# Reordering the weight splits of a two-layer attention trunk on eight cores: three chunks a unit ahead, and some work at the layers' ends

## The chip, the cores and the metric

The kernel runs on the eight cores of one Trainium2 chip. Each core writes one block of 128 rows of the output and computes all that this block needs by itself; the cores don't talk to each other. The metric is the device time in microseconds (us) of the slowest core. Engine names in the profile: PE is TensorE's matmul, PEld its weight load, DVE is VectorE, ACT is ScalarE, POOL is GpSimd, SP is the engine whose queue issues the DMAs.

## What is computed

The reference has two layers over a sequence of 1024 rows of width 1024. Cut to what matters:

```python
# layer 0: differential causal attention, 8 heads with two sub-heads of 64 each
u = rms_norm(h, g) * (1 + scale) + shift          # scale, shift, gate: silu(c) @ ada_w + ada_b
q, k, v, z = split(u @ a_w_in, 4)
q, k = rms_norm(q, gq), rms_norm(k, gk)            # per sub-head
p = softmax(q @ k.T * d**-0.5 - slope * dist)      # causal, one for each sub-head
o = rms_norm((p0 - lam * p1) @ v, gs) * (1 - lambda_init) * silu(z)
h = h + gate * (o @ a_w_out)
# shared keys and values of the second layer, from h
k_s, v_s = split(ukv @ w_kv, 2)
# layer 1: attention over a window of 128, 16 query heads on 2 key heads, with sinks
q, z = split(u @ b_w_in, 2)
o = window_attention(rms_norm(q), k_s, v_s, sinks) * silu(z)
h = h + gate * (o @ b_w_out)
```

## The kernel before, in words

**Units and chunks.** The first layer's input weights are worked through in eight units, one per head. A unit has eight chunks of 128 x 512 values. `project(u, i, chunks)` (from line 617) multiplies row tile i (of eight) with the chunks of unit u. Every product is made of three matmuls (`three`, lines 613 to 615): high part by high part, high by low, low by high. So each chunk is split into a high half, rounded by ScalarE (`split_high`, line 1009, executed at 1012), and a low half, the difference, made by VectorE or GpSimd (`split_low`, line 433, executed at 436). A unit 8 holds the weights of the first layer's output (`out_a`).

**Where chunks live.** The halves stand in a ring of eleven slots (`slot_free`, line 401): the first three chunks of the next unit fit beside the eight of this one, and its fourth needs the first chunk of this unit to be used for the last time, in `project(u, 7)`. The raw chunks come by DMA into four buffers; `load_w` (line 443) waits until the low half of the chunk four before is made. All DMAs are issued by SP in one order, written out by hand, and among the chunk loads stand loads of `ada_w` (`load_ada`, line 473) into two buffers, each of which waits for the block two before to be used by `later_modulation` (line 1471, executed at 1452), VectorE's modulation blocks.

**Names used below.** c0 to c7 are the eight chunks of the unit that comes next. In the loops' own terms c0 is `k + 8` where u is the running unit and k = 8u, and in the loop of the next unit the same chunk is its `k`; so `k + 13` in one pass and `k + 5` in the next are both c5.

**A pass.** Each engine has its own order, written out by hand. In the pass of unit u, head h = u - 1 is attended to while unit u is projected. TensorE: the first scores of head h, `project(u, 0)`, then `turn_keys(2h + 1)` (lines 644 to 652), the second half of the keys, then further projections with scores (667, 668), turns of the weights (677) and products (686) between them; near the end `turn_queries(u)`, `project(u, 6)`, `turn_keys(2u)`, `project(u, 7)`. The keys go the way PE turn, ACT high part (1056, 1057), DVE low part (1510, 1511), then scores. Before a turn, VectorE sums squares (`group_sums`, 1482, 1484), ScalarE makes roots (1042, 1044), and VectorE refines and applies them (`group_norm`, 1443 to 1499). `masked_max` (1534) adds the mask to scores in PSUM and takes the maximum; `combine` (1551) subtracts the two sub-heads' weights.

In the pass before the change, VectorE ends with the low part of the keys, c3, the modulation block 7; the next begins with two masked maxima, c5, sums, c7, norm. GpSimd makes c0, c2, c4 and c6, after the mask's halving for the next head (`halve`, line 562). ScalarE makes c0, c1 and c2 in the last third of the pass.

**The end of layer 0.** After unit 7 come the last head's scores and the output products `out_a(t, half, heads)` for two row tiles t and two halves of columns, with `turn_keys(15)`, `turn_weights`, `turn_last_out(t)`, `gate_as_rows` and `turn_rows(0)` between them. Half of the output weights come as four paired loads (`raw_out`).

**The second layer.** `project_b` makes queries, `keys_values` the shared keys and values, `project_gates(bank, half)` (lines 876 to 878) the gates; `turn_b_queries(1)` and the turn of the keys stand between the two halves of the gates, and `b_scores` follows. VectorE copies the gate's columns (`gcol`, line 1924) before its first `b_masked_max`.

```python
def split_low(eng, k):
    eng.wait_ge(w_high[k % 2], k // 2 + 1)
    eng.tensor_tensor(w_lo[:, w_slot(k), :], raw_chunk(k), w_hi[:, w_slot(k), :].bitcast(F32),
                      ALU.subtract).then_inc(w_low[k % 2], 1)
```

Of the kernel before, what the change touches and what calls it, by code (L numbers as in the profile page):

```python
# [22 lines left out]
P = 128  # L23
SEQ = 1024
D = 1024
KD = D // P
# [19 lines left out]
ADA_UNIT = 8  # L46
# [3 lines left out]
M_A_GATE, M_KV_SHIFT, M_KV_SCALE, M_B_SHIFT, M_B_SCALE, M_B_GATE = range(ADA0, 64, KD)  # L50
# [57 lines left out]
def build(nc, x_rows, par, par_rows, dist_a, dist_b, ada_w, w_all, w_b, w_kv, out):  # L108
    ctx = ExitStack()
    with ctx:  # L110
# [331 lines left out]
        def _(sp):  # L442
# [64 lines left out]
            for u in range(1, A_HEADS):  # L507
                k = 8 * (u + 1)
                for c in range(4):
                    load_w(k + c)  # L510
                if u == 1:

                    load_w(k + 4)
                    load_w(k + 5)
                    load_w(k + 6)
                    for i in range(2):
                        load_ada(2, i)
                else:
                    for i in range(2, ADA_UNIT - 1):
                        load_ada(u, i)  # L520
                    load_w(k + 4)
                    load_ada(u, ADA_UNIT - 1)
                    load_w(k + 5)
                    if u + 1 < A_HEADS:
                        load_ada(u + 1, 0)
                    load_w(k + 6)
                    load_w(k + 7)
                    if u + 1 < A_HEADS:
                        load_ada(u + 1, 1)
                if u == 1:  # L530
                    load_w(k + 7)
# [20 lines left out]
        def _(pool):  # L552
# [29 lines left out]
            for u in range(1, A_HEADS):  # L582
                gate_clamp(u)
                gate_silu(u)
                if u == 1:

                    pool.wait_ge(w_low[0], KD + 1)
                    split_low(pool, 2 * KD + 2)
                else:
                    halve(u)  # L590

                    pool.wait_ge(w_low[0], 4 * (u + 1))
                    for k in range(8 * (u + 1), 8 * (u + 2), 2):
                        split_low(pool, k)

            for k in range(OUT_PAIRED, OUT_PAIRED + KD, 2):
# [12 lines left out]
        def _(pe):  # L609
# [224 lines left out]
            out_a(0, 1, range(3, 5))  # L834
            weigh(h, 0)
            turn_weights(h, 1)
            out_a(0, 1, range(5, 6))
            turn_last_out(0)
            pe.wait_ge(gate_cols, 1)
            pe.wait_ge(a_copied, 2 * A_HEADS)  # L840
            gate_as_rows(range(KD)).then_inc(gate_rows, 1)
            out_a(0, 1, range(6, h))
            pe.wait_ge(o_split, A_HEADS)
            for half in range(2):
                out_a(0, half, (h,)).then_inc(y_mm, 1)
            weigh(h, 1)
            out_a(1, 1, range(0, 4))

            def turn_rows(t):

# [35 lines left out]

            turn_rows(0)
            turn_last_out(1)
            out_a(1, 1, range(4, h))
            pe.wait_ge(o_split, A_HEADS + 1)  # L890
            for half in range(2):
                out_a(1, half, (h,)).then_inc(y_mm, 1)
# [21 lines left out]

            turn_b_queries(0)
            pe.wait_ge(ub_low, 1)
            project_gates(0, 0)
            turn_b_queries(1)
            pe.wait_ge(b_normed, 3)
            for t in range(2):  # L920
                mm = pe.transpose(ps[:, 2, t * P:(t + 1) * P], kn_b[:, t, :], ident[:, :])
            mm.then_inc(b_turned, 1)
            S_BANK = (4, 6)

            def b_scores(g):
# [82 lines left out]
        def _(act):  # L1008
# [92 lines left out]
            def out_high(h):  # L1101
                act.wait_ge(o_turned, h + 1)
                act.activation(oT_hi[:, h, :], ps[:, B_OUT, 2 * P:FW], ACT.Identity, scale=prm[:, C_SUB:C_SUB + 1]).then_inc(o_high, 1)
# [128 lines left out]
            for u in range(2, A_HEADS):  # L1232
                h, k = u - 1, 8 * u
                if u > 2:
                    copy_out(u - 1, NT - 1)
                    squares(2 * h + 1)
                    split_high(k + 7)
                    roots(2 * h + 1)
                copy_out(u, 0)
                keys_high(2 * h + 1)  # L1240
                out_high(h - 1)
                exps(h, 0)
                copy_out(u, 1)
                copy_out(u, 2)
                weights_out(h, 0)
                exps(h, 1)
                copy_out(u, 3)
                squares(2 * u)
                gate(u)
                out_squares(h, 0)  # L1250
                roots(2 * u)
                copy_out(u, 4)
                weights_out(h, 1)
                split_high(k + 8)
                copy_out(u, 5)
                out_squares(h, 1)
                queries_high(u)
                split_high(k + 9)
                out_roots(h)
                split_high(k + 10)  # L1260
                copy_out(u, 6)
                keys_high(2 * u)
                for j in range(11, 15):
                    split_high(k + j)
# [3 lines left out]
            squares(2 * h + 1)  # L1268
            roots(2 * h + 1)
            split_high(k + 7)  # L1270
            for j in range(8, 10):
                split_high(k + j)
            keys_high(2 * h + 1)
            split_high(k + 10)
            out_high(h - 1)
            for j in range(11, 14):
                split_high(k + j)
            exps(h, 0)
# [160 lines left out]
        def _(dve):  # L1439
# [260 lines left out]
            for u in range(2, A_HEADS):  # L1700
                h, k = u - 1, 8 * u
                for s in range(2):
                    masked_max(h, 0, 0, s)
                if u > 2:
                    split_low(dve, k + 5)
                    group_sums(2 * h + 1)
                    split_low(dve, k + 7)
                    group_norm(2 * h + 1)
                later_modulation(u, 0)
                keys_low(2 * h + 1)  # L1710
                out_low(h - 1)
                later_modulation(u, 1)
                for s in range(2):
                    masked_max(h, 0, 1, s)
                later_modulation(u, 2)
                masked_max(h, 1, 0, 0)
                combine(h, 0)
                masked_max(h, 1, 0, 1)
                later_modulation(u, 3)
                for s in range(2):  # L1720
                    masked_max(h, 1, 1, s)
                later_modulation(u, 4)
                combine(h, 1)
                group_sums(2 * u)
                later_modulation(u, 5)
                group_norm(2 * u)
                later_modulation(u, 6)
                queries_low(u)
                split_low(dve, k + 9)
                out_variance(h)  # L1730
                out_norm(h)
                keys_low(2 * u)
                split_low(dve, k + 11)
                later_modulation(u, 7)

            h, k = A_HEADS - 1, 8 * A_HEADS
            for s in range(2):
                masked_max(h, 0, 0, s)
            split_low(dve, k + 5)
            group_sums(2 * h + 1)  # L1740
            group_norm(2 * h + 1)
            split_low(dve, k + 7)
# [1 line left out]
            for s in range(2):  # L1744
                masked_max(h, 1, 0, s)
            keys_low(2 * h + 1)
            split_low(dve, k + 9)
            out_low(h - 1)
            for s in range(2):
                masked_max(h, 0, 1, s)  # L1750
            for s in range(2):
# [169 lines left out]
            for p in range(4, KD):  # L1921
                gates_low(p)

            dve.tensor_copy(gcol[:, :, :], mod[:, M_B_GATE:M_B_GATE + KD].unsqueeze(2).to_broadcast([P, KD, P])).then_inc(gate_cols, 1)
            dve.wait_ge(bias_b_done, 1)
            b_masked_max(0)
            b_clamp(0)
            b_masked_max(1)
            b_sink_logits(0)
            b_masked_max(2)  # L1930
            b_masked_max(3)
            b_sink_logits(1)
# [95 lines left out]
```

## Time and profile before

| what | us |
|---|---|
| time before, median of 3 runs (lowest to highest) | 457.62 (456.47 to 458.34) |
| the profiled execution's own time | 457.1 |
| its span on core 0, the slowest | 454.1 |
| spans of the eight cores | 449.0 to 454.1 |
| PE busy on core 0 | 429.1 (94%) |
| DVE busy | 351.1 (77%) |
| ACT busy | 264.3 (58%) |
| POOL busy | 78.6 (17%) |

The span runs from a core's first to its last instruction; the time holds 3.0 us more. The rows further down are from that execution, of core 0 where nothing else is said. In a timeline a row is: start in us, length in us, engine, line, operation, what it writes and reads, and in brackets how long the engine idled before it and what ended that. Matmuls are pipelined, so successive rows of PE overlap.

### The profile page before, as it was taken

The numbers are of one execution on the slowest core, as the hardware profiler recorded it, in microseconds if no ns is written. First come the engines' busy times: TensorE is split into PE (matmuls) and PEld (weight loads), VectorE is DVE, ScalarE is ACT, GpSimd is POOL, SyncE is SP. The second block draws the span as 40 slices with busy tenths as digits, with TensorE's granted clock in tenths as the row PEclk, the third lists the DMA queues.
The fourth block names the chain that finished last, engine by engine and source line by source line (L and its number), as shares of the span: only waits on it lengthen the run. The fifth ranks groups of instructions, "written<-read, shape, count | busy, mean of one in ns | idle before, by whom it ended". The sixth has DMA issues, their size and how long they took to land.

```text
span 454.1 us, 7666 instructions; the slowest of 8 cores (449.0 to 454.1 us)
## 1 busy us (share of the span) xinstructions
PE 429.1 (94%) x2728; PEld 370.6 (82%) x2728; DVE 351.1 (77%) x753; ACT 264.3 (58%) x614; POOL 78.6 (17%) x80
## 2 busy tenths in 40 slices
PE   5799899999999999999999999998999899998996
PEld 3788788998899799789969978996998686486862
DVE  1579995878997988989798898979868766587542
ACT  5777766665465474646547454654745847574730
POOL 0000042020023103303210330321033360000110
PEclk9999999999999999999999999999999899999999
DMA  8999982154435743752765376367406947719201
GB/s 200 314 321 340 315 232 61 25 137 113 147 94 162 209 154 105 188 205 94 169 205 157 99 201 193 94 167 205 140 24 156 316 166 211 287 58 276 95 0 46
DMA packets 28261, 75.85 MB, mean 167 GB/s; under 512 B 3008, under 2 KB 3264, under 8 KB 27968
## 3 DMA queue, kind: packets, MB, share of 16 engines
q1 hardware_dynamic: 28224, 75.37, 56.0%
q8 instruction: 21, 0.34, 0.3%
q14 instruction: 16, 0.13, 0.1%
HBM read 74.84 MB, written 0.52 MB: 166 GB/s over the span
## 4 chain that ended last, share of the span: by engine, by line
PE 68%; DVE 19%; ACT 5%; DMA 3%; issue 3%; SPq 1%; DVEq 0%; ACTq 0%
PE ps L613 12%; PE ps L615 12%; PE ps L614 12%; PE ps L869 6%; PE ps L686 6%; DVE w_lo L436 5%; DMA ada<-ada_w 3%; PE ps L667 3%; PE ps L677 3%; PE ps L668 3%; DVE adabuf L1452 2%; DVE ada L1452 2%; DVE e L1534 2%; PE ps L955 2%; PE ps L883 2%
## 5 line engine op out<-in xcount | busy, mean ns | idle before, releaser
L613 PE MATMUL ps<-w_hi,u_hi 128*128 128x256 f32 (+1 forms) x512 | 163.6, 320 | 5.3 <-DVE w_lo L436 3.1
L615 PE MATMUL ps<-w_hi,u_lo 128*128 128x256 f32 (+1 forms) x512 | 158.8, 310 | 0.0
L614 PE MATMUL ps<-w_lo,u_hi 128*128 128x256 f32 (+1 forms) x512 | 158.7, 310 | 0.0
L613 PEld LDWEIGHTS ps<-w_hi,u_hi 128*128 128x128 f32 x512 | 97.6, 191 | 14.9 <-DVE w_lo L436 6.1
L614 PEld LDWEIGHTS ps<-w_lo,u_hi 128*128 128x128 f32 x512 | 97.6, 191 | 5.6 <-issue 0.5
L615 PEld LDWEIGHTS ps<-w_hi,u_lo 128*128 128x128 f32 x512 | 97.4, 190 | 5.4
L1452 DVE CUSTOM_DVE_ANT_0 adabuf<-adabuf,c_silu,prm 128x1024 f32<-128x1024 f32 x52 | 82.0, 1579 | 0.0
L1064 ACT ACTIVATE e<-e,negm 128x1024 f32<-128x1024 f32 (+1 forms) x31 | 33.8, 1093 | 27.2 <-DVE negm L1534 27.2
L1012 ACT ACTIVATE w_hi<-raw 128x512 fp32r<-128x512 f32 x68 | 40.9, 622 | 14.7 <-DMA raw<-w_all 14.5
L436 POOL TENSOR_TENSOR w_lo<-raw,w_hi 128x512 fp32r<-128x512 f32 x27 | 37.8, 1401 | 62.3 <-ACT w_hi L1012 62.3
L1030 ACT ACTIVATE st<-ps 128x256 f32<-128x256 f32 x64 | 24.2, 387 | 29.7 <-PE ps L615 29.4
L436 DVE TENSOR_TENSOR w_lo<-raw,w_hi 128x512 fp32r<-128x512 f32 x41 | 35.9, 883 | 0.6 <-ACT w_hi L1012 0.3
L667 PE MATMUL ps<-kk,qst 128*128 128x512 f32 (+1 forms) x64 | 26.2, 410 | 2.4 <-issue 1.9
L686 PE MATMUL ps<-st,aT 128*128 128x128 f32 x226 | 27.7, 275 | 0.0
L686 PEld LDWEIGHTS ps<-st,aT 128*128 128x128 f32 x226 | 26.6, 192 | 0.2 <-ACT aT L1073 0.2
L668 PE MATMUL ps<-kk,qst 128*128 128x512 f32 (+1 forms) x64 | 25.0, 390 | 0.0
L1534 DVE CUSTOM_DVE_ANT_0 e<-ps,bias,negm 128x512 f32<-128x512 f32 x31 | 22.1, 748 | 2.9 <-PE ps L668 2.6
L1534 DVE CUSTOM_DVE_ANT_0 e<-ps,bias 128x512 f32<-128x512 f32 (+1 forms) x31 | 18.8, 625 | 4.6 <-PE ps L668 3.2
L1510 DVE TENSOR_TENSOR kk<-ps,kk 64x512 fp32r<-64x512 f32 x16 | 10.9, 684 | 14.2 <-ACT kk L1057 14.1
L566 POOL TENSOR_SCALAR ez<-ez 128x256 f32<-128x256 f32 x8 | 3.4, 426 | 99.0 <-ACT st L1030 99.0
L1551 DVE SCALAR_TENSOR_TENSOR e<-e,ratio 128x1024 f32<-128x1024 f32 (+1 forms) x15 | 19.3, 1289 | 0.5
L737 PE MATMUL ps<-x_diag,x_row 128*128 128x128 f32 x128 | 15.8, 280 | 3.7 <-DVE x_diag L1586 2.8
(254 smaller groups left out, 729.7 us busy)
## 6 DMA issues: line engine op xcount, KB each, us to landing
adabuf<-ada_w SPq DMA_DIRECT2D x52, 512.0 KB, 4.7
raw<-w_all SPq DMA_DIRECT2D x68, 256.0 KB, 4.4
wb_ring<-w_b SPq DMA_DIRECT2D x15, 512.0 KB, 11.3
ada<-ada_w SPq DMA_DIRECT2D x12, 512.0 KB, 13.5
x_row<-x_rows SPq DMA_DIRECT2D x8, 512.0 KB, 10.4
raw_out<-w_all SPq DMA_DIRECT2D x4, 512.0 KB, 7.9
raw<-w_b SPq DMA_DIRECT2D x3, 512.0 KB, 12.2
wb_u<-w_b SPq DMA_DIRECT2D x3, 512.0 KB, 16.7
```

The lines of the kernel that those rows point to most:

```text
L436: eng.tensor_tensor(w_lo[:, w_slot(k), :], raw_chunk(k), w_hi[:, w_slot(k), :].bitcast(F32), ALU.subtract).then_inc(w_low[k % 2], 1)
L613: pe.matmul(o, s_hi, w_hi[:, s, t], start=start, stop=False)
L614: pe.matmul(o, s_hi, w_lo[:, s, t], start=False, stop=False)
L615: return pe.matmul(o, s_lo, w_hi[:, s, t], start=False, stop=stop)
L667: pe.matmul(o, qst[:, 0, 2 * t + s, :], kk[:, s, lo:hi], start=True, stop=False)
L668: mm = pe.matmul(o, qst[:, 1, 2 * t + s, :], kk[:, s, lo:hi], start=False, stop=True)
L686: mm = pe.matmul(weighed_out(h, t), turned_weights(h, t)[:, j * P:(j + 1) * P], st[:, V0 + NT * (h % 2) + j, :], start=(j == t), stop=(j = ...
L869: mm = pe.matmul(ps[:, bank, :], rows[:, c, :], wb_chunk(n), start=(c == 0), stop=(c == KD - 1))
L1012: act.activation(w_hi[:, w_slot(k), :], raw_chunk(k), ACT.Copy).then_inc(w_high[k % 2], 1)
L1064: act.activation(e, e, ACT.Exp, scale=-1.0, bias=negm[:, t, s:s + 1], accum_out=lsum[:, t, s:s + 1]).then_inc(exped, 1)
L1452: dve.tensor_tensor_reduce(weights, weights, c_silu[:, :], 1.0, prm[:, C_ADAB + j:C_ADAB + j + 1], ALU.mult, ALU.add, mod[:, j:j + 1]).the ...
L1534: dve.tensor_tensor_reduce(e, ps[:, score_bank(h, t, c) + s, lo - FW * c:hi - FW * c], bias[:, t, lo:hi], -1.0, negm[:, t, 2 + s:3 + s] if ...
```

## The change

In each pass of units 2 to 7, ScalarE makes the high halves of c0, c1 and c2 earlier: after the last output's high part, after the second and after the fourth copy that follows the exponentials' start and the roots. VectorE makes their three low halves itself, between maxima and modulation blocks, and GpSimd only those of c4 and c6. VectorE makes c5 at the end of the pass, and the modulation block 7 that stood there goes into the next pass, behind its first two maxima; there c7 comes ahead of the sums. SP's order of loads follows: c5 and c6 come before the last modulation loads.

In the last section ScalarE makes the high part of the last keys and of the last output ahead of three output weights, and VectorE `out_low` ahead of one. TensorE takes one chunk of `out_a(0, 1)` before `turn_last_out(0)` and not after the gate's turn, and five chunks of `out_a(1, 1)` and not four before `turn_rows(0)`. In the second layer the queries' and keys' turns go ahead of the last two of eight gate chunks, and the copy of `gcol` behind the first sink logits.

```diff
@@ SP
-                    for i in range(2, ADA_UNIT - 1):
+                    for i in range(2, ADA_UNIT - 2):
                         load_ada(u, i)
                     load_w(k + 4)
+                    load_ada(u, ADA_UNIT - 2)
+                    load_w(k + 5)
+                    load_w(k + 6)
                     load_ada(u, ADA_UNIT - 1)
-                    load_w(k + 5)
                     if u + 1 < A_HEADS:
                         load_ada(u + 1, 0)
-                    load_w(k + 6)
                     load_w(k + 7)
@@ GpSimd
-                    pool.wait_ge(w_low[0], 4 * (u + 1))
-                    for k in range(8 * (u + 1), 8 * (u + 2), 2):
+                    pool.wait_ge(w_low[0], 4 * u + 6)
+                    for k in range(8 * (u + 1) + 4, 8 * (u + 2), 2):
                         split_low(pool, k)
@@ TensorE
-            out_a(0, 1, range(5, 6))
+            out_a(0, 1, range(5, h))
             turn_last_out(0)
...
             gate_as_rows(range(KD)).then_inc(gate_rows, 1)
-            out_a(0, 1, range(6, h))
...
-            out_a(1, 1, range(0, 4))
+            out_a(1, 1, range(0, 5))
...
             turn_rows(0)
             turn_last_out(1)
-            out_a(1, 1, range(4, h))
+            out_a(1, 1, range(5, h))
...
-            project_gates(0, 0)
+            project_gates(0, 0, range(6))
             turn_b_queries(1)
...
+            project_gates(0, 0, range(6, KD))
@@ ScalarE, the passes
                 out_high(h - 1)
+                split_high(k + 8)
                 exps(h, 0)
                 copy_out(u, 1)
+                split_high(k + 9)
                 copy_out(u, 2)
...
                 roots(2 * u)
+                split_high(k + 10)
                 copy_out(u, 4)
                 weights_out(h, 1)
-                split_high(k + 8)
                 copy_out(u, 5)
                 out_squares(h, 1)
                 queries_high(u)
-                split_high(k + 9)
                 out_roots(h)
-                split_high(k + 10)
                 copy_out(u, 6)
@@ ScalarE, the last section
             split_high(k + 7)
-            for j in range(8, 10):
+            keys_high(2 * h + 1)
+            out_high(h - 1)
+            for j in range(8, 11):
                 split_high(k + j)
-            keys_high(2 * h + 1)
-            split_high(k + 10)
-            out_high(h - 1)
@@ VectorE, the passes
                 if u > 2:
-                    split_low(dve, k + 5)
+                    later_modulation(h, 7)
+                    split_low(dve, k + 7)
                     group_sums(2 * h + 1)
-                    split_low(dve, k + 7)
                     group_norm(2 * h + 1)
...
                 masked_max(h, 1, 0, 1)
+                dve.wait_ge(w_low[0], 4 * u + 4)
+                split_low(dve, k + 8)
                 later_modulation(u, 3)
                 for s in range(2):
                     masked_max(h, 1, 1, s)
+                split_low(dve, k + 9)
                 later_modulation(u, 4)
...
                 group_norm(2 * u)
+                split_low(dve, k + 10)
                 later_modulation(u, 6)
                 queries_low(u)
-                split_low(dve, k + 9)
                 out_variance(h)
                 out_norm(h)
                 keys_low(2 * u)
                 split_low(dve, k + 11)
-                later_modulation(u, 7)
+                split_low(dve, k + 13)
@@ VectorE, the last section and the second layer
-            split_low(dve, k + 5)
...
+            out_low(h - 1)
             split_low(dve, k + 9)
-            out_low(h - 1)
...
-            dve.tensor_copy(gcol[:, :, :], ...).then_inc(gate_cols, 1)
             dve.wait_ge(bias_b_done, 1)
             b_masked_max(0)
             b_clamp(0)
             b_masked_max(1)
             b_sink_logits(0)
+            dve.tensor_copy(gcol[:, :, :], ...).then_inc(gate_cols, 1)
```

## Rows read from the trace of the kernel before

**Rows 1.** The cores: span and mean granted clock, core 6.

```profile
core 6: 453.1 us, clock 0.991
```

**Rows 2.** Windows: stretch, us, busy by engine, PEclk, DMA; core 0 twice, core 6.

```profile
242.73:282.27 39.54, 38.82 (x270) 35.42 (x268) 34.52 (x70) 22.35 (x54) 8.61 (x7) 1.00 0.58 160
...
124.07:322.71 198.64, 194.26 (x1338) 177.10 (x1336) 173.49 (x346) 111.64 (x270) 43.10 (x35) 1.00 0.55 160
...
125.19:322.68 197.49, 194.85 (x1337) 177.10 (x1336) 171.91 (x346) 111.75 (x270) 46.03 (x35) 1.00 0.51 160
```

**Rows 3.** Timeline of VectorE, the restart of unit 6.

```profile
263.69 1.63 DVE L436 TENSOR_TENSOR w_lo<-raw,w_hi 128x512 fp32r<-128x512 f32 x1
265.24 1.27 DVE L1452 CUSTOM_DVE_ANT_0 adabuf<-adabuf,c_silu,prm 128x1024 f32<-128x1024 f32 x1
...
266.56 0.69 DVE L1534 CUSTOM_DVE_ANT_0 e<-ps,bias 128x512 f32<-128x512 f32 x1
...
267.78 0.96 DVE L436 TENSOR_TENSOR w_lo<-raw,w_hi 128x512 fp32r<-128x512 f32 x1
268.66 0.67 DVE L1482 TENSOR_REDUCE n_ssum<-sq 128x8 f32<-128x512 f32 x1
...
269.45 0.68 DVE L436 TENSOR_TENSOR w_lo<-raw,w_hi 128x512 fp32r<-128x512 f32 x1
...
270.66 0.69 DVE L1499 TENSOR_TENSOR st<-st,n_rs 128x512 f32<-128x512 f32 x1
```

**Rows 4.** Timelines of ScalarE, GpSimd and TensorE, the same restart.

```profile
262.25 1.67 ACT L1012 ACTIVATE w_hi<-raw 128x512 fp32r<-128x512 f32 x3
...
263.48 1.29 POOL L436 TENSOR_TENSOR w_lo<-raw,w_hi 128x512 fp32r<-128x512 f32 x1 [1.25 <-ACT w_hi L1012]
...
268.40 0.63 ACT L1012 ACTIVATE w_hi<-raw 128x512 fp32r<-128x512 f32 x1 [0.51 <-DMA raw<-w_all]
...
268.80 0.50 PE L613 MATMUL ps<-w_hi,u_hi 128*128 128x512 f32 x1 [0.47 <-DVE w_lo L436]
...
271.41 0.66 PE L652 MATMUL ps<-ident,st 128*128 128x128 f32 x4 [0.25 <-DVE st L1499]
```

**Rows 5.** Timelines of VectorE, ScalarE and TensorE, the last section.

```profile
348.81 0.17 DVE L1443 TENSOR_TENSOR n_ysq<-n_y 128x8 f32<-128x8 f32 x1 [0.52 <-ACT n_y L1044]
...
351.97 1.15 ACT L1012 ACTIVATE w_hi<-raw_out 128x512 fp32r<-128x512 f32 x2 [2.67 <-DMA raw_out<-w_all]
...
355.74 0.47 PE L667 MATMUL ps<-kk,qst 128*128 128x512 f32 x1 [1.91 <-issue]
...
363.34 1.03 PE L677 MATMUL ps<-ident,e 128*128 128x128 f32 x8
```

**Rows 6.** Windows in the last section, columns as in Rows 2: core 0, then core 6.

```profile
353.50:360.00 6.50, 4.59 (x14) 3.38 (x13) 5.54 (x11) 5.38 (x10) 3.18 (x3) 0.74 0.98 285
...
355.50:360.00 4.50, 4.42 (x20) 3.69 (x21) 4.46 (x11) 3.55 (x6) 1.86 (x2) 1.00 1.03 332
```

**Rows 7.** Timeline of VectorE, late in the pass of unit 6.

```profile
294.50 2.31 DVE L1452 CUSTOM_DVE_ANT_0 adabuf<-adabuf,c_silu,prm 128x1024 f32<-128x1024 f32 x1
...
297.98 0.75 DVE L1503 SCALAR_TENSOR_TENSOR qst<-ps,gqk,qst 128x512 fp32r<-128x512 f32 x1 [1.16 <-ACT qst L1050]
```

**Rows 8.** Timelines of VectorE and GpSimd, splits ahead of the first pass.

```profile
61.94 3.48 DVE L436 TENSOR_TENSOR w_lo<-raw_early,w_hi 128x512 fp32r<-128x512 f32 x2
...
63.13 1.74 POOL L436 TENSOR_TENSOR w_lo<-raw,w_hi 128x512 fp32r<-128x512 f32 x1
```

**Rows 9.** Timeline of TensorE on core 6, the last section.

```profile
355.58 0.47 PE L667 MATMUL ps<-kk,qst 128*128 128x512 f32 x1 [1.78 <-issue]
```

**Rows 10.** Timelines of TensorE and VectorE, the first layer's tail and the second layer.

```profile
369.78 0.33 PE L701 MATMUL ps<-ident,ob 128*128 128x128 f32 x1 [0.71 <-DVE ob L1778]
...
378.29 1.09 PE L860 MATMUL ps<-ident,h_hat 128*128 128x128 f32 x8 [0.91 <-ACT h_hat L1309]
...
414.06 0.48 DVE L1873 CUSTOM_DVE_ANT_0 e_b<-ps,bias_b,b_nsink 128x256 f32<-128x256 f32 x1 [0.99 <-PE ps L931]
```

More of the change, by code:

```diff
@@ L1922, in _ @@
                 gates_low(p)
-            dve.tensor_copy(gcol[:, :, :], mod[:, M_B_GATE:M_B_GATE + KD].unsqueeze(2).to_broadcast([P, KD, P])).then_inc(gate_cols, 1)
             dve.wait_ge(bias_b_done, 1)
@@ L1929, in _ @@
             b_sink_logits(0)
+            dve.tensor_copy(gcol[:, :, :], mod[:, M_B_GATE:M_B_GATE + KD].unsqueeze(2).to_broadcast([P, KD, P])).then_inc(gate_cols, 1)
             b_masked_max(2)
```

## The prediction

> **What bounds the kernel now.** I read the cores first, because the time is that of the slowest. The profiled execution took 457.1 us: 454.1 us of span on core 0 and 3.0 around it. Core 6 is 1.0 shorter [rows 1]. The median of the runs shown is 457.62, so 0.5 above the execution that I count in. TensorE is busy for 94% of the span, so I looked next for where it is not.
>
> I cut the span into passes, from one unit's first turn of attention weights to the next. The five passes in which units 3 to 7 start take 198.64 us on core 0, 39.7 each on the mean, and 197.49 on core 6 [rows 2]. TensorE has the same work in each; what differs is how a pass restarts.
>
> The **restart** is the stretch from VectorE's c3, which follows the last low half of the keys, to TensorE's next turn of keys. VectorE's timeline of unit 6 shows it [rows 3]: c3 starts at 263.69, then come a modulation block, two masked maxima, c5, the sums, c7 and the norm, and TensorE turns the keys at 271.41 [rows 4]. That is 7.72 us, in which TensorE idles 0.47 for c5 and 0.25 for the keys [rows 4]. The whole pass is 39.54 [rows 2], so 31.82 lie outside the restart; by the mean pass the five restarts take 7.9 on the mean.
>
> Last I read the end of the first layer. Core 0's TensorE idles 1.91 before the scores at 355.74, as ScalarE's keys stand behind two output weights that wait 2.67 for their DMA [rows 5]. Its granted clock is 0.74 on the mean of that stretch [rows 6], between its full 2.4 GHz and 1.2.
>
> **The three early chunks.** c0 to c2 go to ScalarE and VectorE half a pass earlier. No row shows TensorE waiting for one of them, so this gives nothing directly. VectorE makes c0 and c2 where GpSimd did, and c1 elsewhere: two more splits of 0.60. GpSimd's c0 used to stretch a modulation block from 1.27 to 2.31, and that block ends 1.16 before the queries need VectorE [rows 3, 7]. So 1.2 is added and 1.0 taken, ahead of an idle time that absorbs the rest: 0. If the idle time were gone, 0.2 per pass would count. ScalarE's three splits of 0.6 move into gaps ahead of its exponentials: 0, and if those were full, 0.6 on the weights' turn.
>
> **SP's queue.** c4 to c6 can be fetched half a pass earlier, since the low halves that free their buffers are earlier. c7 still waits for c3. It now stands behind two modulation loads, whose buffers are free by then: 0. The next unit's second modulation load waits for the block that moves, some 3 us later, with four chunk loads queued behind it; the last of those was held until c7's low half anyway, and none is needed before the exponentials of the pass: 0, or at most a microsecond if a load is late.
>
> **The restart after.** c3 is unchanged: it waits for GpSimd's c4, issued 0.21 before it, and ends at 265.32 [rows 3, 4]. Now c6 is ready early: ScalarE took c3 to c5 in 1.67 [rows 4], so a fourth is done by about 264.5, before c4 ends at 264.77. Two such streams side by side stand in the trace once: GpSimd's split took 1.74, and VectorE's two 3.48, 1.74 each, one engine waiting for the other each time [rows 8]. So c5 costs 1.74 and ends at 267.06. A c5 in this place is what the trace of before doesn't show. Its bounds are 0.60, if it slips in ahead, and 1.74; I take 1.74, since there as here GpSimd is already waiting when VectorE's split begins.
>
> From 266.98 (successive operations overlap by 0.08): two maxima of 0.61, to 268.20. The moved modulation block 1.20, to 269.40. c7 is loaded once c3 is done; before, ScalarE took it 3.08 after that and was done at 269.03 [rows 4], so VectorE need not wait: 0.60, to 270.00. Sums and variance 0.87 (0.79 to where c7 followed, and the overlap). Then comes a wait that is new: the roots are ScalarE's, and c7's split, which filled that time, is now ahead of the sums. In the last section, where nothing fills it, the gap is 0.52 [rows 5]. Newton 0.61, keys 0.69, TensorE 0.06 later [rows 3, 4]: the turn is at **272.75, a restart of 9.06** instead of 7.72. TensorE's next projections stand behind it in a fixed order: nothing covers it.
>
> A pass is then 31.82 + 9.06 = 40.88, five are 204.4. That is **+5.8** on core 0 and **+6.9** on core 6.
>
> **The last section.** Its restart has the same c5 and no moved block, and its gap for the roots was there already: c5's 1.74 in place of some 1.0 (0.96 in unit 6 [rows 3]) makes +0.7. ScalarE's keys no longer wait for output weights, so TensorE's own work is the path. On core 0 it was done 1.91 before 355.74, at 353.8; with 0.7 added and a little overlap the scores are at 354.4. Core 0 had 355.74, core 6 355.58 [rows 5, 9]. From there to the turn of the weights core 0 took 7.60, to 363.34 [rows 5]. A mean clock of 0.74 over 6.50 us [rows 6] is the lower clock for 3.4 of them, which loses 1.7 of work at most, 1.4 as part of it was idle. That leaves 6.2, and 6.3 with the exponentials, which follow four splits on ScalarE: the turn is at 360.7. Core 0 gains **2.6**, core 6, which had its full clock there [rows 6], **1.2**.
>
> **The tail.** The idle 0.71 before the turn of the last output [rows 10] is covered by one chunk group more; ScalarE's copy of the gate then ends last, so I count 0.4. One more group, 0.7 of matmuls, stands before the turn of the rows, where TensorE idled 0.91 [rows 10], and is off the path behind it. Together **1.1**.
>
> **The second layer.** Turning queries and keys two chunks earlier brings nothing: VectorE waits 0.99 for the first scores [rows 10], and those follow the same sum of TensorE's work. The gate's copy, 0.7, moves into VectorE's later wait for scores: 0, and if it stood on the path, 0.7.
>
> **Sum.** Core 0: 454.1 + 5.8 - 2.6 - 1.1 = 456.2. Core 6: 453.1 + 6.9 - 1.2 - 1.1 = 457.7, now the slowest, as every core would have the same restart and it starts the passes late (125.19 against 124.07 [rows 2]). With 3.0 around it 460.7, and 0.5 for the median: **461.2 us**, 0.8% slower.
>
> **Rivals.** *VectorE slips in.* c5 goes ahead of GpSimd's c6, which then runs beside the maxima (one operand in PSUM). c5 ends at 265.9, the block at 268.3, c7 waits for ScalarE until 269.03 and ends at 269.63, and the turn, 2.75 later, is at 272.38: 8.7, passes of 40.5, core 6 +5.0. That is 459.3, no change that can be told. For it: c6 needs only be 0.6 late. Against it: [rows 8].
>
> *The other side: GpSimd out of the way.* If c4 on GpSimd came behind c3, c3 and c5 would be done at 264.9, the block at 267.3, c7 would be loaded a microsecond earlier and done at 268.6, and the turn would come at 271.35: 7.7, passes of 39.5, core 6 +0.0, **454.3**. It decides where c3 starts before 263.48. Against it: c4 started before c3 and held it to 1.63 or 1.64 in all five passes. By the Trainium skill, Trainium Architecture — The Big Picture, "The five engines, in one table", GpSimd streams elementwise work at half VectorE's rate; taking two splits a pass from it should then pay, and by an estimate from that factor the time would come out near this rival's. The rows agree on the factor (1.29 against 0.68 [rows 3, 4]), but show the saving ahead of an idle time [rows 7].
>
> *The clock.* The turn of keys is 1.34 later, on top of the 0.72 that TensorE idled, so it idles about 2 us in each pass, part of it for c7. Core 0's 1.91 went with the lower clock, core 6's 1.78 with none [rows 5, 6, 9]. A drop costs 1.4; three in five passes on the slowest core give 465.4. The Trainium skill, TensorE: Matmul & The Clock Gate, "HAM oscillation — how this bites in real kernels", tells of a loop in which TensorE's wait puts it back to the low clock in every pass; by that rule all five would pay.
>
> *Nothing done.* That early chunks relieve no wait is in the sum already; that only the end counts (-2.3 on core 6) is the second rival's case.
>
> **Chances.** A measurement of this kernel tells about 0.5% from no change, 2.3 us. Forecast 0.44, VectorE slips in 0.20, GpSimd out of the way 0.18, clock 0.18. The forecast's own range is 459 to 463 (a restart wrong by a few tenths counts five times); a quarter of it is no change. So faster 0.18, same 0.20 + 0.11, slower 0.33 + 0.18. The range goes from 454.5 to 465.0, which leaves out about half of the two outer cases.
>
> **What would show it.** Right: passes of 40.5 to 41.2 alike on all cores; c5 at 1.7 directly behind c3; a gap of 0.5 after the variance in each pass; TensorE waiting for the keys before their turn; no wait for output weights before the last scores, and full clock after them. Wrong: c3 or c5 at 0.7, passes under 39.6, or the turn of keys without a wait. Clocks under 1.00 inside the passes would speak for the last rival.

## The result, and the profile after the change

The changed kernel takes 464.91 us (median; 463.4 lowest) where the kernel before takes 457.82 beside it: ratio 1.0148, 95% interval 1.011 to 1.0187. It is slower by 7.1 us by the medians and by 6.8 by the ratio; the prediction said 461.2, slower by 3.6. One of its four executions, of 508.52, in which six cores ran at a lower clock, is left out of the ratio but not of the median (464.5 without it), and the same goes for such executions of the kernels further down.

The profiled execution took 463.4: 461.6 of span on core 5 and 1.8 around it. The cores, as in [rows 1]:

```profile
core 0: 458.4 us, clock 0.995
...
core 5: 461.6 us, clock 0.992
core 6: 460.8 us, clock 0.992
```

Windows by pass, from turn of weights to turn of weights (columns as in [rows 2]). Core 0: the pass of unit 6, the last section, and the five passes together:

```profile
247.66:288.72 41.06, 38.78 (x269) 35.49 (x268) 35.56 (x72) 22.11 (x54) 6.01 (x5) 1.00 0.50 155
...
329.79:368.45 38.66, 37.44 (x252) 33.84 (x250) 32.50 (x69) 24.45 (x54) 9.86 (x7) 1.00 0.46 139
124.44:329.79 205.35, 193.97 (x1338) 177.47 (x1337) 177.62 (x356) 110.61 (x270) 30.04 (x25) 1.00 0.49 154
```

Core 5, the slowest: its first three passes and the sum of the five.

```profile
124.09:166.51 42.42, 40.16 (x269) 36.77 (x268) 35.50 (x72) 22.10 (x54) 6.00 (x5) 0.96 0.48 149
166.51:208.22 41.71, 39.01 (x270) 35.47 (x268) 35.12 (x71) 22.60 (x55) 6.07 (x5) 1.00 0.55 148
208.22:250.91 42.69, 40.43 (x268) 36.77 (x269) 35.67 (x72) 21.83 (x53) 6.02 (x5) 0.96 0.50 153
...
124.09:333.00 208.91, 197.21 (x1337) 179.99 (x1336) 177.13 (x356) 110.71 (x270) 30.10 (x25) 0.98 0.50 151
```

There are two things to see. The passes have a floor of 41.06, the same on all eight cores; in the kernel before they took 39.3 to 40.4, 39.54 in [rows 2]. And some passes of some cores lie up to 1.65 above that floor. Core 5 has three of them, 3.6 us in all, and core 5 is the time.

**The floor** is the restart. VectorE's timeline of unit 6, core 0, which answers to [rows 3]:

```profile
268.77 3.41 DVE L436 TENSOR_TENSOR w_lo<-raw,w_hi 128x512 fp32r<-128x512 f32 x2
272.21 0.69 DVE L1534 CUSTOM_DVE_ANT_0 e<-ps,bias 128x512 f32<-128x512 f32 x1
...
273.44 1.28 DVE L1452 CUSTOM_DVE_ANT_0 adabuf<-adabuf,c_silu,prm 128x1024 f32<-128x1024 f32 x1
274.65 0.68 DVE L436 TENSOR_TENSOR w_lo<-raw,w_hi 128x512 fp32r<-128x512 f32 x1
...
276.65 0.17 DVE L1443 TENSOR_TENSOR n_ysq<-n_y 128x8 f32<-128x8 f32 x1 [0.52 <-ACT n_y L1045]
...
277.26 0.69 DVE L1499 TENSOR_TENSOR st<-st,n_rs 128x512 f32<-128x512 f32 x1
```

GpSimd and TensorE beside it, as in [rows 4]:

```profile
268.64 3.00 POOL L436 TENSOR_TENSOR w_lo<-raw,w_hi 128x512 fp32r<-128x512 f32 x2 [11.24 <-ACT w_hi L1013]
...
275.39 0.50 PE L614 MATMUL ps<-w_hi,u_hi 128*128 128x512 f32 x1 [0.64 <-DVE w_lo L436]
...
278.00 0.66 PE L653 MATMUL ps<-ident,st 128*128 128x128 f32 x4 [1.64 <-DVE st L1499]
```

From c3 at 268.77 to the turn of keys at 278.00 are 9.23; 9.06 were forecast and 7.72 measured before. Two splits of VectorE take 3.41 beside two of GpSimd. The gap for the roots is 0.52. TensorE waits 0.64 for c7 and 1.64 for the keys, where it waited 0.47 and 0.25.

**Above the floor, the clock.** TensorE on core 5 around the turn of keys of its first pass, first its timeline, then the granted clock by windows:

```profile
151.81 0.50 PE L614 MATMUL ps<-w_hi,u_hi 128*128 128x512 f32 x1 [0.61 <-DVE w_lo L436]
...
154.43 1.11 PE L653 MATMUL ps<-ident,st 128*128 128x128 f32 x4 [1.65 <-DVE st L1499]
...
157.45 0.40 PE L615 MATMUL ps<-w_lo,u_hi 128*128 128x512 f32 x1
```

```profile
154.00:155.00 1.00, 0.57 (x3) 0.57 (x4) 1.00 (x2) 0.00 (x0) 0.00 (x0) 0.50 1.04 367
...
158.00:159.00 1.00, 1.00 (x6) 0.82 (x5) 0.97 (x3) 0.00 (x0) 0.00 (x0) 1.00 0.74 180
```

After the two waits the clock is at 0.50, 1.2 GHz, for some 3.4 us, and the pass takes 42.42, 1.36 more than the floor. That is so in 3 of these 40 passes of the eight cores, and in none of the 40 before.

**Above the floor, a late load.** Timelines of SP and VectorE on core 6, in the pass that takes 42.30:

```profile
191.90 0.33 SPq L481 DMA_DIRECT2D adabuf<-ada_w  x1
192.27 1.85 SPq L449 DMA_DIRECT2D raw<-w_all  x4
196.32 13.62 SPq L481 DMA_DIRECT2D adabuf<-ada_w  x4
...
203.61 1.28 DVE L1452 CUSTOM_DVE_ANT_0 adabuf<-adabuf,c_silu,prm 128x1024 f32<-128x1024 f32 x1 [2.10 <-DMA adabuf<-ada_w]
```

SP holds the unit's second modulation load until the moved block 7 is done, at 191.8. It then issues it and four chunk loads within 2.2 us. The third modulation load follows at 196.3 and lands 7.3 us later, where the median for such loads on this core is 4.4; VectorE waits 2.10 for it ahead of maxima. VectorE has 20 such waits in the 40 passes, 14.2 us in all; before there were 2, of 0.72 in all. Most are absorbed: three passes are longer by 0.5 or more for them (41.56, 41.71 and 42.30).

**The end.** The last section is 38.66 on core 0 for 40.80 before, and 38.81 on core 6 for 39.60. These two are not all: it is now 38.65 to 38.81 on every core, where it was 37.64 to 40.80, so on cores 1, 2, 4 and 7 it became longer by 0.3 to 1.0, and over the eight cores the mean gain is 0.2. TensorE's clock is 1.00 after the last keys, where [rows 6] had 0.74. From the last turn of weights to the end core 0 takes 89.95 for 90.76 and core 6 89.94 for 90.98.

Core 0 adds up as +0.5 (a later first pass), +6.7, -2.1, -0.8: 4.3, its span's growth. Core 5, now the slowest, had 452.3 and grew by 9.3: +0.1, +10.8 in the passes, -0.6, -1.0.

### The profile page after: what moved, and what is told of

It reads as the page before. It is cut to its first block, busy times and chain, and to the rows that moved or that the text cites. A ratio compares the mean times of both kernels' runs of the same rounds, so it can differ in the third digit from the quotient of the medians.

```text
span 460.8 us, 7672 instructions; the slowest of 8 cores (457.6 to 461.6 us)
## 1 busy us (share of the span) xinstructions
PE 429.5 (93%) x2728; PEld 371.5 (81%) x2728; DVE 357.2 (78%) x765; ACT 262.9 (57%) x614; POOL 64.1 (14%) x68
## 4 chain that ended last, share of the span: by engine, by line
PE 62%; DVE 20%; DMA 7%; ACT 5%; issue 4%; SPq 1%; DVEq 0%; ACTq 0%
PE ps L614 11%; PE ps L616 11%; PE ps L615 11%; PE ps L869 6%; PE ps L687 5%; DVE w_lo L436 4%; DMA ada<-ada_w 3%; DVE adabuf L1452 3%; PE ps L678 3%; DMA raw_out<-w_all 2%; PE ps L668 2%; PE ps L669 2%; DVE ada L1452 2%; DVE e L1534 2%; DMA adabuf<-ada_w 2%
## 5 line engine op out<-in xcount | busy, mean ns | idle before, releaser
L1452 DVE CUSTOM_DVE_ANT_0 adabuf<-adabuf,c_silu,prm 128x1024 f32<-128x1024 f32 x52 | 66.3, 1278 | 3.1 <-DMA adabuf<-ada_w 3.1
L436 DVE TENSOR_TENSOR w_lo<-raw,w_hi 128x512 fp32r<-128x512 f32 x53 | 48.3, 925 | 0.6 <-ACT w_hi L1013 0.3
L436 POOL TENSOR_TENSOR w_lo<-raw,w_hi 128x512 fp32r<-128x512 f32 x15 | 22.3, 1504 | 67.3 <-ACT w_hi L1013 67.3
L668 PE MATMUL ps<-kk,qst 128*128 128x512 f32 (+1 forms) x64 | 25.8, 404 | 1.4 <-DVE negm L1534 1.3
L669 PE MATMUL ps<-kk,qst 128*128 128x512 f32 (+1 forms) x64 | 24.4, 381 | 0.0
L1043 ACT ACTIVATE n_y<-n_var 128x12 f32<-128x12 f32 (+1 forms) x16 | 3.3, 209 | 31.4 <-DVE n_var L1484 31.4
```

Source lines behind the costliest of these rows:

```text
L668: pe.matmul(o, qst[:, 0, 2 * t + s, :], kk[:, s, lo:hi], start=True, stop=False)
L669: mm = pe.matmul(o, qst[:, 1, 2 * t + s, :], kk[:, s, lo:hi], start=False, stop=True)
L1452: dve.tensor_tensor_reduce(weights, weights, c_silu[:, :], 1.0, prm[:, C_ADAB + j:C_ADAB + j + 1], ALU.mult, ALU.add, mod[:, j:j + 1]).the ...
```

## The experiments

**The end alone.** The kernel before with the new orders of the last section, the tail and the second layer:

```diff
-            for j in range(8, 10):
+            keys_high(2 * h + 1)
+            out_high(h - 1)
+            for j in range(8, 11):
...
-            out_a(0, 1, range(5, 6))
+            out_a(0, 1, range(5, h))
```

> The kernel before with only the parts of the change behind the passes: the last section's order, the output chunks, the second layer. My theory (the restarts cost the time, the end gives some back): passes of 39.5 as before; turn of weights to turn of weights in the last section 38.7 for 39.6 to 40.8, the tail 0.8 to 1.0 shorter; together 1.8 to 3.0 less, about 455.2 us. Rival (the end moves nothing, what it seems to give is only the passes' lateness): 457.6 us.

Measured: 454.77 us, ratio 0.9945 (0.9926 to 0.9965). Passes are 39.3 to 40.5 as before, the last section 37.5 to 39.2, the tail 89.9 to 90.1. The end gives back 2.5 us by the ratio, so by the two ratios, 1.0148 and 0.9945, the passes of the full change cost some 9.

**c7 behind the sums.**

```diff
-                    split_low(dve, k + 7)
                     group_sums(2 * h + 1)
+                    split_low(dve, k + 7)
                     group_norm(2 * h + 1)
```

> The changed kernel with VectorE's c7 put back between the sums and the norm. My theory (VectorE's chain from c3 to the keys' norm sets the pass, and its gap of 0.52 for the roots is new time): c7's 0.6 fills the gap, passes of 40.54 instead of 41.06, five times 0.52 less, about 462.3 us. Rival (the loads, or the three early chunks, set the pass): passes of 41.06 and 464.9 us.

Measured: 464.17 us, ratio 1.0164 (1.0146 to 1.0182). Windows of core 6, two passes:

```profile
124.09:164.54 40.45, 38.78 (x269) 35.49 (x268) 35.45 (x72) 22.21 (x54) 6.00 (x5) 1.00 0.51 156
164.54:206.56 42.02, 40.34 (x270) 36.92 (x269) 35.46 (x72) 22.21 (x54) 6.01 (x5) 0.96 0.47 152
```

The floor fell to 40.45 as the theory had it, but the time hardly did, and there the expectation missed. The pass needs its modulation loads 0.6 earlier and they are issued no earlier: 30 waits, 45.5 us in all, up to 3.08. And 9 of 40 passes have the lower clock. So the floor's gain went into the two disturbances, late loads and drops of the clock.

**Chunk loads first.** SP issues the next unit's first three chunk loads ahead of the held modulation load:

```diff
-                for c in range(4):
+                for c in range(3):
                     load_w(k + c)
+                if u > 2:
+                    load_ada(u, 1)
+                load_w(k + 3)
...
-                    if u + 1 < A_HEADS:
-                        load_ada(u + 1, 1)
```

> The changed kernel with SP issuing the next unit's first three chunk loads ahead of the modulation load that waits for the moved block 7. My theory (the held load bunches five loads, so a later modulation load lands late on some cores; that is a part of 0.5 to 1.2 in a pass and not the whole): undisturbed passes stay at 41.06, VectorE no longer waits for a modulation load in the middle of a pass (0.2 to 2.1 now, in 1 to 4 passes of each core), the slowest core gains about 1: 464 us. Rival (SP's queue is the cause of the whole slowdown): passes near 39.5 and about 458 us.

Measured: 462.79 us, ratio 1.0116 (1.0098 to 1.0134). VectorE's waits for modulation loads fall from 20 to one of 0.18, and the floor stays:

```profile
123.47:328.81 205.34, 194.01 (x1338) 177.52 (x1337) 177.25 (x356) 110.47 (x270) 30.05 (x25) 1.00 0.53 154
```

Two of 40 passes still drop the clock (42.54 and 42.61). The held load is shown to be the cause of the late ones. It is worth about 2 of the 7 us by the medians of two comparisons, 1.5 by their ratios, whose intervals overlap, and not the whole.

**GpSimd out of the restart.** VectorE makes c4 and c6 too:

```diff
-                    for k in range(8 * (u + 1) + 4, 8 * (u + 2), 2):
-                        split_low(pool, k)
...
-                split_low(dve, k + 11)
-                split_low(dve, k + 13)
+                for c in range(11, 15):
+                    split_low(dve, k + c)
```

> The changed kernel with VectorE making c4 and c6 too, so that GpSimd makes no low half in the passes. My theory (c3 and c5 take 1.7 each because GpSimd's splits run beside them, 3.41 for the two): four splits of 0.6 take 2.44, the restart falls from 9.23 to about 8.25, passes of 40.1, five times 1.0 less, about 460 us, although VectorE has two splits more. Rival (VectorE's amount of work sets the pass): 1.2 more per pass, 42.3, about 471 us.

Measured: 458.08 us, ratio 1.0024 (1.0006 to 1.0043). VectorE's restart, core 0:

```profile
265.80 2.50 DVE L436 TENSOR_TENSOR w_lo<-raw,w_hi 128x512 fp32r<-128x512 f32 x4
268.33 0.69 DVE L1531 CUSTOM_DVE_ANT_0 e<-ps,bias 128x512 f32<-128x512 f32 x1
```

Four splits alone take 2.50, two beside GpSimd's took 3.41. The floor is 40.14, 0.92 less with two splits more. VectorE's amount of work does not set the pass; what stands between c3 and the norm does. By the Trainium skill, SBUF — State Buffer, "SBUF: two separate sides", a VectorE operation with two inputs in SBUF and a GpSimd operation that reads it lock each other out for a whole instruction. The trace agrees: 1.7 for a split beside GpSimd's, 0.62 alone. Modulation loads are late here too, 32 waits of 18.9 us in all, and nearly all are absorbed: two passes are longer for them (40.73 and 41.49).

**The early chunks alone.** Early chunks, SP's order and the end as changed; c5, sums, c7 and block 7 where they were before:

```diff
-                    later_modulation(h, 7)
-                    split_low(dve, k + 7)
+                    split_low(dve, k + 5)
                     group_sums(2 * h + 1)
+                    split_low(dve, k + 7)
...
-                split_low(dve, k + 13)
+                later_modulation(u, 7)
```

> The changed kernel with its early chunks (c0 to c2 on ScalarE and VectorE, SP's order) and its end, but with c5, the sums, c7 and the block 7 in the places that they had before. My theory (the early chunks cost next to nothing, the new order of the restart is what costs): the block 7 is stretched by a microsecond as GpSimd's c6 now runs beside it, c5 then costs 0.6, passes of 39.7 to 40.1, about 456 to 458 us. Rival (the early chunks cost the time): passes near 41 and 463 us or more.

Measured: 459.27 us, ratio 1.0036 (1.0009 to 1.0064); all passes 40.39 to 40.44. VectorE, core 0:

```profile
265.66 1.71 DVE L436 TENSOR_TENSOR w_lo<-raw,w_hi 128x512 fp32r<-128x512 f32 x1
267.30 2.31 DVE L1452 CUSTOM_DVE_ANT_0 adabuf<-adabuf,c_silu,prm 128x1024 f32<-128x1024 f32 x1
```

GpSimd beside it:

```profile
265.53 3.00 POOL L436 TENSOR_TENSOR w_lo<-raw,w_hi 128x512 fp32r<-128x512 f32 x2 [11.22 <-ACT w_hi L1013]
```

The stretch of block 7 to 2.31 was expected, its price was 0.3 too low. The early chunks alone cost 4.2 us against the end alone by the two ratios, 0.7 to 0.8 in a pass, nearly half of what the passes of the full change cost: c6 is ready early, GpSimd runs it directly behind c4, and VectorE's block beside it is held.

**The block in the gap.** The kernel before with the new end, and block 7 ahead of the keys' low part:

```diff
+                later_modulation(u, 7)
                 keys_low(2 * u)
                 split_low(dve, k + 11)
-                later_modulation(u, 7)
```

> The kernel before with the change's end parts, and the block 7 put ahead of the keys' low part, where VectorE waits 0.69; the splits as before. My theory (each piece of VectorE's work between c3 and the keys' norm costs its length, until TensorE is the bound): 0.5 to 1.2 less per pass, but not under TensorE's 38.8, passes of 38.9 to 39.3, about 452 us. Rival (the restart waits for c5's and c7's loads anyway): passes as in the kernel with the end parts alone, 39.3 to 40.4, 454.8 us.

Measured: 456.44 us, ratio 0.9973 (0.995 to 0.9997), no better than the end alone. The shortest pass is 39.67. My theory missed here. VectorE, core 0:

```profile
261.79 1.83 DVE L1451 CUSTOM_DVE_ANT_0 adabuf<-adabuf,c_silu,prm 128x1024 f32<-128x1024 f32 x1
263.67 0.68 DVE L1509 TENSOR_TENSOR kk<-ps,kk 64x512 fp32r<-64x512 f32 x1
...
269.97 0.69 DVE L436 TENSOR_TENSOR w_lo<-raw,w_hi 128x512 fp32r<-128x512 f32 x1 [0.90 <-ACT w_hi L1012]
```

The block does not fit a gap of 0.69, so the keys are late; and behind, VectorE waits 0.90 for c7, whose load starts only when c3 is done. In the kernel before the block in the restart stood beside that load.

**A longer wait.** The changed kernel with the next modulation block moved from behind the norm to ahead of the sums:

```diff
                     split_low(dve, k + 7)
+                    later_modulation(u, 0)
                     group_sums(2 * h + 1)
                     group_norm(2 * h + 1)
-                later_modulation(u, 0)
+                if u == 2:
+                    later_modulation(u, 0)
```

> The changed kernel with the next modulation block ahead of the sums too, so that TensorE waits 1.2 longer for the keys: 2.9 instead of 1.65. My theory on the clock (a longer wait before the turn of keys makes the drop more frequent): passes of 42.3 without a drop, and a drop to half the clock of some 3 us, worth 1.4 to 1.6, in more than half of all passes, where it is 3 of 40 now; about 475 us. Rival (how long TensorE waits there does not matter, drops stay as rare): 471 us, a drop in one pass of ten or fewer.

Measured: 475.75 us in the profiled execution, the lowest of three (the others took 486.35 and 489.2). Windows of core 0, two passes:

```profile
124.60:168.42 43.82, 40.35 (x269) 36.70 (x268) 35.56 (x72) 22.11 (x54) 6.03 (x5) 0.96 0.47 145
168.42:210.70 42.28, 38.79 (x270) 35.50 (x269) 35.43 (x72) 22.11 (x54) 6.03 (x5) 1.00 0.48 150
```

In 35 of 40 passes the clock drops: 28 of them take some 1.5 more than the 42.28 of a pass without a drop, 7 some 2.4 more, with the lower clock for about twice as long (0.92 on the mean of the pass for 0.96). So the wait ahead of the keys brings the drops, and 1.2 us more of it turned 3 in 40 into 35. The Trainium skill, TensorE: Matmul & The Clock Gate, "HAM oscillation — how this bites in real kernels", tells of such a loop in every pass; the trace comes near it at a wait of 2.86 (35 of 40), not at 1.65 (3 of 40).

**The restart rebuilt.** Early chunks kept, VectorE makes c3 to c6, c7 in the gap for the roots, block 7 ahead of the keys' low part (with GpSimd's splits out as above):

```diff
-                    later_modulation(h, 7)
-                    split_low(dve, k + 7)
                     group_sums(2 * h + 1)
+                    split_low(dve, k + 7)
...
+                later_modulation(u, 7)
                 keys_low(2 * u)
```

> The changed kernel with its early chunks kept and the restart written anew: VectorE makes c3 to c6 alone, the modulation block 7 goes ahead of the keys' low part, where VectorE waits 1.29 for ScalarE, and c7 goes between sums and norm. My theory (only what stands on VectorE between c3 and the keys' norm counts): 2.4 for four splits, 1.2 for the maxima, 0.9 sums, 0.6 c7 in the gap for the roots, 1.2 to the norm's end, a restart of 6.4 and a pass of 38.2 by VectorE, so that TensorE's own work of some 38.8 becomes the bound: passes of 38.9 to 39.1, no wait for modulation loads, about 452 us. Rival (VectorE's amount of work, one microsecond more per pass than before, sets the pass): passes over 40.5, 462 us or more.

Measured: 451.39 us, ratio 0.9865 (0.9836 to 0.9895): faster than both kernels. VectorE's restart on core 0, then the five passes of core 4:

```profile
260.37 1.28 DVE L1449 CUSTOM_DVE_ANT_0 adabuf<-adabuf,c_silu,prm 128x1024 f32<-128x1024 f32 x1
261.69 0.69 DVE L1507 TENSOR_TENSOR kk<-ps,kk 64x512 fp32r<-64x512 f32 x1
...
263.11 2.50 DVE L436 TENSOR_TENSOR w_lo<-raw,w_hi 128x512 fp32r<-128x512 f32 x4
```

```profile
122.71:315.87 193.16, 192.88 (x1337) 177.87 (x1336) 172.30 (x366) 110.49 (x270) 15.09 (x15) 1.00 0.50 164
```

TensorE is busy for 192.88 of 193.16: it is the bound on this core. Other cores have passes up to 40.2, and the trace shows where those come from. VectorE and TensorE in the longest, on core 6:

```profile
183.34 1.28 DVE L1449 CUSTOM_DVE_ANT_0 adabuf<-adabuf,c_silu,prm 128x1024 f32<-128x1024 f32 x1 [1.60 <-DMA adabuf<-ada_w]
186.16 0.47 PE L665 MATMUL ps<-kk,qst 128*128 128x512 f32 x1 [1.52 <-issue]
```

Block 7 waits for its load, so the keys and then the scores are late. VectorE has five such waits in the 40 passes, 5.0 us in all where none was expected, and those passes are five of the six over 39.3; in the sixth, of 39.57, TensorE waits 0.54 for c7.

**Without the early chunks.** The rebuilt restart, but c0 to c2 split late as before, and c6 behind the sums:

```diff
-                split_high(k + 8)
                 exps(h, 0)
...
                 weights_out(h, 1)
+                split_high(k + 8)
```

> The rebuilt restart without the early chunks: c0 to c2 split late as in the kernel before (c0 and c2 by GpSimd, c1 by VectorE, SP's order as before), VectorE makes c3, c4 and c5, after the two maxima the sums, c6, c7 and the norm. Theory A (the early chunks give only that c6 is there in time): c6's 0.6 stands behind the sums, where the gap for the roots takes only one split, so 0.6 more in VectorE's chain, of which TensorE's bound hides a part: passes of 38.9 to 39.3, about 453 us. Theory B (without early chunks the loads come too late for a short restart): passes of 39.7 or more, as with the block in the gap, 455 us or more.

Measured: 455.54 us, ratio 0.9956 (0.9936 to 0.9976), passes from 39.7: the number of theory B, but hardly its mechanism. VectorE and TensorE on core 0:

```profile
259.30 0.68 DVE L436 TENSOR_TENSOR w_lo<-raw,w_hi 128x512 fp32r<-128x512 f32 x1
...
262.38 1.28 DVE L1452 CUSTOM_DVE_ANT_0 adabuf<-adabuf,c_silu,prm 128x1024 f32<-128x1024 f32 x1 [0.62 <-DMA adabuf<-ada_w]
...
265.19 0.47 PE L668 MATMUL ps<-kk,qst 128*128 128x512 f32 x1 [1.14 <-issue]
```

c1's split again stands ahead of the block 7, so the keys are late, as with the block in the gap: TensorE waits 0.97 to 1.14 before its scores in all 40 passes. Late loads add little: the block waits for its load in 4 of them, 0.62 at most. Against the rebuilt kernel the early chunks, with SP's order and c6's place that go with them, are worth about a microsecond per pass, but only once nothing of GpSimd's stands in the restart.

**Loads in another order.** The rebuilt kernel with a modulation load ahead of c7's:

```diff
                         load_ada(u + 1, 0)
+                        load_ada(u + 1, 1)
                     load_w(k + 7)
-                    if u + 1 < A_HEADS:
-                        load_ada(u + 1, 1)
```

> The rebuilt kernel with SP issuing the next unit's second modulation load ahead of c7's load, as its buffer is free earlier there. My theory (the longer passes of the rebuilt kernel, 39 to 40.2 for 38.62, come from loads that bunch behind c7's): VectorE's 5 waits for a modulation load (5.0 in all) go, passes of 38.6 to 38.9 on all cores, about 450.4 us. Rival (those passes have another cause, or c7's load now comes later): 451.4 us or more.

Measured: ratio 0.9904 (0.9881 to 0.9928), which is some 453 us; the median of all eight executions is 455.17. It gained nothing; the interval overlaps the rebuilt kernel's, so a loss is not shown either. The profiled execution, of 456.85, has 9 waits for modulation loads where the rebuilt kernel has 5, and c7's load now comes behind half a megabyte: ScalarE waits 4.43 for it in one restart of core 3:

```profile
312.03 0.63 ACT L1009 ACTIVATE w_hi<-raw 128x512 fp32r<-128x512 f32 x1 [4.43 <-DMA raw<-w_all]
```

So the remedy fell. That late loads make most of the rebuilt kernel's longer passes is what its own trace shows; which order of loads avoids them stays open.

## Why the prediction was right or wrong

- **The restart** was right in mechanism and nearly in size: 9.23 for 9.06, a pass of 41.06 for 40.88. c3 and c5 took 3.41 for 3.37; the gap was 0.52; the rest is 0.13 at the seams. Five passes cost core 0 6.7 for 5.8, five times that 0.17.
- **VectorE slips in, GpSimd out of the way**: neither came. VectorE's c5 waited in all passes. Taking GpSimd away by hand gave 0.92 per pass, by the second rival's mechanism though at another place, where that rival put 1.4.
- **The early chunks at 0** held for ScalarE and for the wait ahead of the queries, which is still 1.29. Their real price, c6 being ready for GpSimd early, stood in the restart's term; by themselves they cost 4.2 us.
- **SP's queue, "0, or at most a microsecond if a load is late"**, is the step that failed. It asked when the four queued chunk loads are needed, not what the modulation load behind them finds on the DMA engines. There were 20 late loads instead of 2, and passes longer by up to 1.24; issuing the chunk loads ahead of the held load gave back 1.5 to 2 us.
- **The clock** was put as a rival, all or nothing, at 1.4 a drop, three drops in five passes. The price was nearly right (1.36 to 1.65), and the longer wait bears out its cause, TensorE's idle time before the keys. But it came beside the forecast's mechanism, not in its place, in 3 of 40 passes. As the slowest of eight cores is the time, a disturbance in few passes can still set it: core 5 had two drops and a late load, 3.6 us above five floors, and 0 stood in the sum.
- **The last section** was sized too well: -2.1 for -2.6 on core 0, -0.8 for -1.2 on core 6. Its c5 cost 0.9 for 0.7. Full clock after the keys came as said. On the four cores whose last section was short before, which the sum did not look at, it brought a loss.
- **The tail**: -0.8 and -1.0 for -1.1. TensorE's waits of 0.71 and 0.91 [rows 10] are 0.20 and 0.21.
- **The second layer** at 0 is not told apart from the tail by any run.

Cores 0, 3 and 4, without a drop or a longer pass, end at 458.4 to 458.7, 0.7 to 1.0 above the 457.7 of the forecast's slowest core; core 5, the most disturbed, ends at 461.6. Of the 7.5 by which the slowest span grew, from 454.1 to 461.6, an undisturbed core thus shows 4.3 to 4.6, and the disturbances bring the other 3. The sum named core 6 as the slowest because it starts its passes late, but that start differs from execution to execution (125.2 before, 123.7 now).

Some of the agreement is luck. The measured 464.9 lies outside the forecast's own range of 459 to 463, and only 0.1 within the wide one. The sum counted 3.0 around the span; in the three executions of the ratio it was 1.8 to 2.7.

## What to carry to other kernels

Price a moved wait by everything queued behind it and by what those transfers then delay, not by their own due time alone. Where the time is the slowest of many cores, a rare disturbance belongs in the sum, not among the rivals. Work put on a second engine is no relief where the two hold each other up: two splits beside GpSimd's took 3.41, four alone 2.50.

## What the runs showed of the hardware

The clock's drop does not follow the length of a wait alone: 9 of 40 passes dropped where TensorE waited 1.4 for c7 and 0.24 for the keys 1.2 later, 3 and 2 of 40 at 0.6 and 1.65, none of 40 at a single 1.62 before the keys (GpSimd out), none at 1.3 for c5 and 0.25 for the keys 2.6 later (early chunks alone), 35 of 40 at 0.6 and 2.86. Each count is of one execution; in another of the early chunks alone, of 462.21, three cores have granted clocks of 0.985 to 0.989, so drops probably come there too. What else decides was not found.
